# Side-by-side products in the up units of the two convolution feed-forward blocks

## What was changed

`conv_ffn` goes, and both convolution blocks call TensorE's `ffn`, as the plain ones do. ScalarE and VectorE lose their `wide` switches: in a convolution block ScalarE now copies the low part of each up unit, VectorE merges and scales it. VectorE's loop has one trip instead of two, since the banks no longer alternate from trip to trip.

```diff
@@ TensorE
-            def conv_ffn():
-                def pair(b):
-                    for a in range(2):
-                        pe.wait_ge(evacuated.sem, evacuated.value(-3))
-                        up_unit(b=b + a, reused=False)
...
             ssd_pairs()
-            conv_ffn()
+            ffn()
...
             down_unit(last=True)
-            conv_ffn()
+            ffn()
             ffn()
@@ ScalarE, gate and up
                         act.wait_ge(su_done.sem, su_done.next())
-                        if wide:
-                            copy_low(0, b)
+                        copy_low(0, b)
                     act.wait_ge(evacuated.sem, evacuated.next())
...
                     act.wait_ge(su_done.sem, su_done.next())
-                    if wide:
-                        copy_low(1, 6)
+                    copy_low(1, 6)
@@ VectorE
                 def taken(w, b, renewed=False):
                     if not renewed:
                         dve.wait_ge(su_done.sem, su_done.next())
-                    if not wide:
-                        evacuate_narrow(w, b)
-                        return
-                    if not renewed:
                         merge(w, b)
                     scale(w)
...
-                with c.repeat(twice, {t: 2 * n for t, n in per_trip(**extra).items()}) as i:
-                    trip(i * 2 + 2, (first + 1) % RING, even)
-                    trip(i * 2 + 3, (first + 1) % RING, odd)
-                unit[0] = u0 + 6 * twice
-                trip(FU - 3, first, even)
+                with c.repeat(FU - 5, per_trip(**extra)) as i:
+                    trip(i + 2, (first + 1) % RING)
+                unit[0] = u0 + 3 * (FU - 5)
+                trip(FU - 3, first)
```

More of the change, by code:

```diff
@@ L1468, in norm @@
             def norm(gain, g0, again=False, h=True, stats=True, renew=True, src=x, sq=squares, ahead=False,
-                     wide=True, columns=None):
+                     columns=None):
                 for b in range(4):
@@ L1486, in norm @@
                     act.wait_ge(su_done.sem, su_done.next())
-                    if wide:
-                        copy_low(0, 4)
+                    copy_low(0, 4)
                     split_next()
@@ L1530, in tap_and_bias @@
                     last.then_inc(conv_base.sem, conv_base.plus())
-                wide = conv is None
                 def gate(j, b=4, renewed=False):
@@ L1562, in give @@
                     f(act_hi[:, s, :, :], hidden, ACT.Copy).then_inc(act_hi_made.sem, act_hi_made.plus())
-                extra = dict(evacuated=2, gate_act=1, hidden_ready=1, act_hi_made=1)
-                if wide:
-                    extra.update(low_copied=2)
+                extra = dict(evacuated=2, gate_act=1, hidden_ready=1, act_hi_made=1, low_copied=2)
                 if conv is not None:
@@ L1844, in _ @@
                     feed_out(j + 3)
-            norm("norm_ffn_g", 0, ahead=True, wide=False)
+            norm("norm_ffn_g", 0, ahead=True)
             ffn(conv=0)
@@ L1929, in _ @@
             downs(4, heads_out, ready=heads_normed, fed=2, split_ahead=True)
-            norm("norm_ffn_g", DK, ahead=True, wide=False)
+            norm("norm_ffn_g", DK, ahead=True)
             ffn(conv=1)
@@ L2208, in merge @@
                 tt(f_in[:, w, :, :], main_part(b), f_in[:, w, :, :], ALU.add).then_inc(step.sem, step.plus())
-            def evacuate_narrow(w, b):
-                tt(f_in[:, w, :, :], bank(b), rows(rstd[:], 2), ALU.mult).then_inc(evacuated.sem, evacuated.plus())
             def scale(w):
@@ L2250, in norm @@
             def norm(gain, g0, take=None, stats=True, renew=True, src=x, sq=squares, total=partial,
-                     ahead=False, wide=True):
+                     ahead=False):
                 for b in range(5):
@@ L2271, in norm @@
                     dve.wait_ge(su_done.sem, su_done.next())
-                    if wide:
-                        merge(0, 4)
+                    merge(0, 4)
                     split_next()
@@ L2363, in give, with trip @@
                        ALU.subtract).then_inc(hid_ready.sem, hid_ready.plus())
-                extra = dict(evacuated=2, gate_act=1, hidden_ready=1, act_hi_made=1, hid_ready=1)
+                extra = dict(evacuated=2, gate_act=1, hidden_ready=1, act_hi_made=1, hid_ready=1, low_copied=2)
                 if conv is None:
-                    extra.update(low_copied=2, vec_step=2)
+                    extra.update(vec_step=2)
                 else:
-                    extra.update(conv_base=2, gate_ready=1, vec_step=5)
-                def trip(j, s, banks, between=lambda: None):
-                    gate(j, banks[0])
+                    extra.update(conv_base=2, gate_ready=1, vec_step=7)
+                def trip(j, s, b=4, between=lambda: None):
+                    gate(j, b)
                     between()
-                    up(j, banks[1])
+                    up(j)
                     dve.wait_ge(su_done.sem, su_done.next())
@@ L2378, in trip @@
                     split_next()
-                even, odd = ((4, 6), (4, 6)) if wide else ((4, 5), (6, 7))
                 gate(0, banks[0], renewed=ahead)
-                up(0, even[1])
+                up(0)
                 give((first + 1) % RING)
-                trip(1, (first + 1) % RING, (banks[1], 6) if wide else odd, third)
-                u0, twice = unit[0], (FU - 5) // 2
-                with c.repeat(twice, {t: 2 * n for t, n in per_trip(**extra).items()}) as i:
-                    trip(i * 2 + 2, (first + 1) % RING, even)
-                    trip(i * 2 + 3, (first + 1) % RING, odd)
-                unit[0] = u0 + 6 * twice
-                trip(FU - 3, first, even)
-                for j, banks in ((FU - 2, odd), (FU - 1, even)):
-                    gate(j, banks[0])
-                    up(j, banks[1])
+                trip(1, (first + 1) % RING, banks[1], third)
+                u0 = unit[0]
+                with c.repeat(FU - 5, per_trip(**extra)) as i:
+                    trip(i + 2, (first + 1) % RING)
+                unit[0] = u0 + 3 * (FU - 5)
+                trip(FU - 3, first)
+                for j in (FU - 2, FU - 1):
+                    gate(j)
+                    up(j)
                     give((first + j - FU) % RING)
@@ L2740, in _ @@
                     feed_out(j + 3)
-            norm("norm_ffn_g", 0, residual(), ahead=True, wide=False)
+            norm("norm_ffn_g", 0, residual(), ahead=True)
             ffn(conv=0)
@@ L2864, in _ @@
             downs(4, heads_out, prepare=lambda j: norm_heads(3) if j == 3 else None, fed=2, split_ahead=True)
-            norm("norm_ffn_g", DK, residual(), ahead=True, wide=False)
+            norm("norm_ffn_g", DK, residual(), ahead=True)
             ffn(conv=1)
```

## What the kernel has to compute

```python
SEQ, D_MODEL, D_FF, FFN_CONV = 256, 1024, 2816, 3

def causal_dwconv(x, w, b):
    k_width = w.shape[0]
    ...
    y = b
    for k in range(k_width):
        y = y + w[k] * xp[:, k:k + s]
    return y

def conv_ffn(xn, up_w, conv_w, conv_b, down_w):
    h = causal_dwconv(xn @ up_w, conv_w, conv_b)
    g, u = h[..., :D_FF], h[..., D_FF:]
    return (jax.nn.silu(g) * u) @ down_w
```

## Baseline

| | us |
|---|---|
| median of 3 runs (lowest, highest) | 1790.76 (1790.58, 1791.19) |
| the profiled run, and its span | 1790.83, 1789.1 |
| TensorE busy | 1775.3 (99%) |
| VectorE busy | 1300.5 (73%) |
| ScalarE busy | 993.3 (56%) |
| mean granted clock of TensorE | 1.00 |

### One profiled run, no edit

How to read it: one execution, slowest core, us unless ns; L and a number is a source line. 1 busy time by engine, 2 the same in 40 slices (tenths; PEclk the granted TensorE clock), 3 DMA queues, 4 the chain that set the end, 5 groups by cost and what they waited for, 6 DMA issues and landing times.

```text
span 1789.1 us, 31988 instructions
## 1 busy us (share of the span) xinstructions
PE 1775.3 (99%) x13046; PEld 1678.2 (94%) x13046; DVE 1300.5 (73%) x1615; ACT 993.3 (56%) x1216; POOL 6.0 (0%) x39
## 2 busy tenths in 40 slices
PE   8999999999999999999999999999999999999998
PEld 8998999999999999999989999998999999998887
DVE  7898677778897777776667577666666667876665
ACT  6678555457666555564445446444544445664444
POOL 1000000000000000000000000000000000000000
PEclk9999999999999999999999999999999999999999
DMA  7563555564634565555555455555645555445562
GB/s 238 163 225 118 176 188 178 188 218 145 190 126 134 174 204 190 171 186 187 181 174 187 165 175 179 187 182 172 203 151 189 186 188 170 158 138 194 181 199 102
DMA packets 241261, 315.83 MB, mean 177 GB/s; under 512 B 8802, under 2 KB 214408, under 8 KB 241160
## 3 DMA queue, kind: packets, MB, share of 16 engines
q1 hardware_dynamic: 237224, 309.01, 52.3%
q10 hardware_dynamic: 3936, 5.38, 1.0%
HBM read 312.76 MB, written 1.09 MB: 175 GB/s over the span
## 4 chain that ended last, share of the span: by engine, by line
PE 96%; DVE 2%; ACT 1%; DMA 0%; issue 0%; SPq 0%; ACTq 0%; DVEq 0%
PE ps L723 18%; PE ps L700 10%; PE ps L702 10%; PE ps L701 10%; PE ps L725 9%; PE ps L751 8%; PE ps L753 8%; PE ps L754 8%; PE ps L694 1%; PE ps L695 1%; PE ps L692 1%; PE ps L780 1%; PE ps L782 1%; PE ps L781 1%; PE ps L1085 1%; DVE weights_lo L2162 1%
## 5 line engine op out<-in xcount | busy, mean ns | idle before, releaser
L2162 DVE TENSOR_TENSOR weights_lo<-raw_weights,weights_hi 128x2048 fp32r<-128x2048 f32 x273 | 625.0, 2290 | 234.7 <-ACT weights_hi L1392 233.5
L1392 ACT ACTIVATE weights_hi<-raw_weights 128x2048 fp32r<-128x2048 f32 x281 | 535.2, 1905 | 197.2 <-DVE scratch L2215 96.9
L723 PE MATMUL ps<-normed,weights_hi 128*128 128x512 f32 x1408 | 499.1, 398 | 0.0
L700 PE MATMUL ps<-normed,weights_hi 128*128 128x256 f32 x1600 | 464.5, 290 | 1.1 <-DVE weights_lo L2162 0.8
L702 PE MATMUL ps<-normed,weights_lo 128*128 128x256 f32 x1600 | 453.5, 283 | 0.0
L701 PE MATMUL ps<-normed,weights_hi 128*128 128x256 f32 x1600 | 453.4, 283 | 0.0
L725 PE MATMUL ps<-normed,weights_lo 128*128 128x256 f32 x1408 | 395.3, 281 | 0.0
L751 PE MATMUL ps<-down_in_hi,weights_hi 128*128 128x256 f32 x1264 | 361.2, 286 | 0.0
L753 PE MATMUL ps<-down_in_lo,weights_hi 128*128 128x256 f32 x1264 | 357.6, 283 | 0.0
L754 PE MATMUL ps<-down_in_hi,weights_lo 128*128 128x256 f32 x1264 | 357.5, 283 | 0.0
L723 PEld LDWEIGHTS ps<-normed,weights_hi 128*128 128x128 f32 x1408 | 264.6, 188 | 63.7
(11 more groups left out here) (310 smaller groups left out, 1693.7 us busy)
## 6 DMA issues: line engine op xcount, KB each, us to landing
raw_weights<-in_ffn_w_gate_up_dram SPq DMA_DIRECT2D x88, 1024.0 KB, 5.1
raw_weights<-in_ffn_up_w_dram SPq DMA_DIRECT2D x44, 1024.0 KB, 5.1
raw_weights<-in_ffn_w_down_dram SPq DMA_DIRECT2D x44, 1024.0 KB, 5.0
raw_weights<-in_ffn_down_w_dram SPq DMA_DIRECT2D x22, 1024.0 KB, 4.9
raw_weights<-in_ssd_in_w_dram SPq DMA_DIRECT2D x19, 1024.0 KB, 5.4
raw_weights<-in_a_w_in_dram SPq DMA_DIRECT2D x14, 1024.0 KB, 5.0
raw_weights<-in_attn_in_w_dram SPq DMA_DIRECT2D x12, 1024.0 KB, 5.3
raw_weights<-in_ssd_out_w_dram SPq DMA_DIRECT2D x8, 1024.0 KB, 5.0
```

What stands on the lines that cost most here:

```text
L700: mm(o, hi, h_hi[:, k, :], start=(k == 0 and a == 0), stop=False, skip_group_check=True)
L723: mm(ps[:, b + a, :], wh[:, k, a * P:(a + 1) * P], h[:, k, :, :].rearrange("p c t -> p (c t)"), start=(k == 0), stop=False, skip_group_che ...
L1392: f(w_hi[:, s, :], raw[:, s, :], ACT.Copy).then_inc(hi_split.sem, hi_split.plus())
L2162: tt(w_lo[:, s, :], raw[:, s, :], f32(w_hi[:, s, :]), ALU.subtract).then_inc(lo_split.sem, lo_split.plus())
```

## A guess before measuring

TensorE, busy 1775.3 of 1789.1 us, was taken as the bound. Per block 2.76 - 1.3 - 0.5 + 2.8 = +3.7 us, +7.5 for both: 1790.8 + 7.5 = 1798.3 us, range 1793.5 to 1804.

## Timing with the edit

New time over old: 1.0037, so close to no change.

The changed kernel takes 1797.38 us in the median of 7 runs (1796.92 to 1798.77), the kernel before 1790.97 us. The ratio of the two is 1.0037, with a 95% interval of 1.0027 to 1.0047: slower by 6.4 us, where 7.5 were forecast. One of the seven runs of the kernel before took 5587.85 us; nothing on record explains it, and it doesn't enter the ratio.

What follows compares the result with a forecast made beforehand.

Steps and rivals of the forecast that it cites:

- The gain: TensorE's gate and up units in the convolution blocks: 0.11 us less each, 2.4 us a block, 4.7 us in the kernel.
- The added work: VectorE, each up unit: one merge more, 0.72 us; loop round 17.02 us against TensorE's 17.06; ScalarE's copies taken as 0.
- the worry about the closing branch: VectorE's loop now closes after each trip: if its round came to 17.3 us, 3.4 us more, 1802 us.
- First wait: Before a block's first down unit: TensorE stands 3.0 us, until 237.3, for VectorE's scale of the second gate unit.
- Second wait: Before a block's third up unit: TensorE stands 1.0 us for VectorE's split; the unit starts 2.76 us later, at 249.7.
- rival D: TensorE's clock falls to 1.2 GHz for one unit after each 3 us stand, adding 2 x 5.7 us: 1810 us; 3%.
- The end: Before a block's last two down units: TensorE stands 2.8 us for VectorE, most of it before the last one.
- A: VectorE's lag is hidden at the block's start and end, so only the 4.7 us gain stands: 1786.1 us; 5%.
- B: VectorE catches up in the loop (round under 16.7 us), so the stand at the block's end is missing: 1792.7 us; 8%.
- C: VectorE sets the loop, merges waiting for ScalarE's late copies: 17.6 us a trip against 17.06, 7.5 us more, 1806 us; 9%.

Runs made afterwards that it cites:

- e5: The changed kernel with the first two and last two trips of both convolution blocks in the old narrow form: 1788.64 us, ratio 0.9987.
- e4: The changed kernel with only the last two trips of the convolution blocks in the old narrow form: 1794.78 us, ratio 1.0021.

## Review

### Why the prediction was right

The forecast of 1798.3 us was 0.9 us high, and its mechanism is the one that the runs show. By its steps:

- **The gain.** A wide trip in the changed blocks takes 17.06 or 17.07 us, as read from the plain block. With the merges gone the kernel is 3.7 us faster; 4.7 was the whole of it, less what the start holds back (17 short units a block count, not 22), as expected for that run. (22 trips at 0.22 us are 4.8, not 4.7; nothing hangs on it.)
- **The added work.** Merge to scale is 0.72 us in the loop, 44 times. The copies cost nothing. VectorE's round was forecast at 17.02 and is 17.04, and in the changed kernel no loop end shows: the worry about the closing branch was for nothing.
- **First wait.** 3.0 us until 237.3; measured 2.99 until 237.26.
- **Second wait: did not come.** u2's split was forecast at 244.61 + 2.76 = 247.37 and came at 247.28. But TensorE was not there: d0 took 7.35 us at the fallen clock, and u2 began at 250.26, not at 249.7. This is the place where rival D was right in its mechanism and wrong in its price. It gave 2 x 5.7 us for the fall; the fall took 1.6 us of TensorE's time, and 1.0 of these took the place of the stand before u2, while the rest was taken back before d10. With VectorE setting the end, the clock cost nothing: the one run of the changed kernel whose mean granted clock was 1.000 took 1796.92 us, and one at 0.998 took 1796.94. The forecast had all but ruled the fall out (3%), from the first 10 us of the kernel before, and here it came in both blocks; that this error left the time alone is luck. A loss on one engine's side must not be added to a loss on another's when the second already covers it.
- **The end: mis-sized.** Forecast 2.8 us of standing before d9 and d10, measured 1.49 before d10 and none before d9. Of the difference, 0.6 us is TensorE's own lateness (u2 at 250.26 for 249.7). The rest is VectorE: from u8's split to d10's it needed 396.81 - 349.51 = 47.30 us, not 47.98. The term is the round of trip 8, put at 17.02 and measured at 366.00 - 349.51 = 16.49. It lies behind the loop, where instructions have fixed addresses: its taps wait 1.16 us for ScalarE, not 1.53 and 1.41. The profile of before had the same split, 1.21 us behind the loop for 1.51 and 1.41 in it; I took the loop's round for a trip that is not in it. (The other 0.15 us of the 0.68 lies in the two rounds behind it.) Twice 0.7 us is 1.4, which takes the forecast of +7.5 to the +6.1 by which the spans differ. The medians differ by 6.4, and the kernel before came out 0.2 higher than the 1790.8 that the sum started from; with these 0.3 and 0.2 the forecast was 0.9 too high. The sign named for this place, 2 to 3 us before d9 and d10, was missed.
- **Rivals.** A (lag hidden) is refuted by the stand at d0, B by VectorE's round of 17.04, C by rounds without a wait for the copy in the changed kernel; D above.
- By the Trainium skill, page "TensorE: Matmul & The Clock Gate", section "Wait — 56ns, not 53.3ns?", a matmul takes columns / 2.4 GHz + 2.5 ns from start to start, which as an estimate would have made the gain 1.8 us. The trace does not agree: the trips of 17.06 against 17.28 say 4.7, and the run without merges agrees with the trips: by the rule it could not have been 3.7 us faster than before.

### What to carry to other kernels

When an engine with 24% idle time (VectorE in the first block before the change) gets more work, don't ask whether it has room on average. Lay its round, waits for other engines included, beside the bound engine's round, and then follow its lag from the start of the stage to the end: if the two rounds are equal, nothing is ever caught up, and the start's lag is paid in full. Before taking away a stand, look what the next thing is for which the same engine is late; here a faster form paid where the helper had slack (the loop), and was best left out at both ends of the stage (e5).

### What the runs showed of the hardware

- TensorE's clock fell to its lower level (1.2 GHz) after a stand of 2.99 us in otherwise dense work, some 0.7 us after work had begun again, and came back while the same unit still ran; 15 matmuls at 0.21 us for 0.12, the two at its edges and a slower first start cost 1.6 us. It can cost more: in the second block of e4, after a stand of 3.00 us, the clock was at the lower level from d0's first matmul at 601.17 until 607.3, and d0 took 8.53 us for 5.76. The profiled run with turned banks shows a fall after stands of 1.77 and 1.79 us in the first block, and none after stands of 1.77 and 1.80 us in the second:

```profile
237.00:241.00 4.00, 4.00 (x23) 4.00 (x22) 2.71 (x6) 3.37 (x4) 0.00 (x0) 0.57 0.67 253
400.00:404.00 4.00, 3.91 (x22) 3.94 (x23) 2.84 (x2) 2.30 (x3) 0.00 (x0) 0.65 0.89 281
602.00:606.00 4.00, 3.25 (x27) 3.28 (x28) 2.80 (x7) 2.03 (x3) 0.00 (x0) 1.00 0.63 217
766.00:771.00 5.00, 4.41 (x37) 4.44 (x38) 4.51 (x6) 3.34 (x6) 0.00 (x0) 1.00 0.77 249
```

  So a stand of under 2 us may or may not do it. This execution took 1799.26 us, 1.9 over its median, and its mean granted clock was 0.998; the other four had 1.000. The fall behind d10 was not hidden, as the one behind d0 was: from d10 to the last residual it is 7.51 us in the first block and 6.03 in the second, 1.5 us. The Trainium skill, page "TensorE: Matmul & The Clock Gate", section "HAM oscillation — how this bites in real kernels", warns that idle gaps between bursts of matmuls bring TensorE's clock down. The trace of the changed kernel agrees (0.50 behind the stand of 2.99 us); these runs add that what a fall costs depends on who sets the end behind it.
- A tap of ScalarE answers VectorE 0.25 to 0.37 us later in the loop than in the same code written out (waits of 1.53 and 1.41 us against 1.16 in the changed kernel). The taps' column addresses come from the loop's register there, which may be why; no run tested it.
